# Who multiplies the attention's exponentials by the reciprocal of their sum: ScalarE in four activations instead of VectorE in one

## The chip, the core and the metric

The program runs on one core of a Trainium2 chip. The core has five engines that work side by side, each through its own queue in order: TensorE (PE in the profile; its weight loads are PEld), VectorE (DVE), ScalarE (ACT), GpSimd (POOL) and SyncE (SP). They hand work to each other through semaphores. The metric is the device time of one execution in microseconds (us); before the change the median of three runs is 3113.2 us (3110.53 to 3113.94).

## What is computed

One decoder layer for 1024 prompt tokens (with 16 meta tokens in front) and 32 sample tokens:

```python
z = x @ w_in                       # pool channels | q | k | v | two gates
A = pool_mixer(z); B = sliding_window_attention(z)
x = LN(alpha*x + (sigmoid(g1)*(A @ w_up_pool) + sigmoid(g2)*(B @ w_up_attn)) @ w_out)
x = LN(alpha*x + peer(x))          # per token 8 heads x 16 experts, rows u and v gathered
```

The attention has 8 query heads on 2 key heads; a block of 128 queries sees 256 keys, and each row is a softmax with a sink in it:

```python
m = maximum(max(s, -1), sink); e = exp(s - m)
p = e / (sum(e, -1) + exp(sink - m))
```

The change is about the division in the last line. `peer` is the bulk of the work: for each of 128 tokens of a block it gathers 128 expert rows of 8 KB (u and v of 1024 floats each), takes the dot product of u with the token, a gelu and a gate weight, and sums the weighted v rows.

## The kernel before, in words

The prompt is cut into groups of 1, 2, 2 and 3 blocks of 128 tokens. While the experts of one group are gathered and summed, the dense part (projections, attention, merge, norm, queries, retrieval of expert numbers) of the next group runs in the gaps. So group 0 stands alone at the start, and the attention of groups 1, 2 and 3 runs inside the expert loop.

The expert loop takes slots in batches of two (128 tokens, one expert each per slot). For a batch: POOL issues the indirect gathers into ring tiles (L845); DVE makes the dot products (L1379); ACT makes gelu (L876), the weight (L879) and, for slots that PE sums, a diagonal matrix of it (L890); PE multiplies that with the v rows and accumulates (L1100). Other slots are summed by DVE (L1390). A ring tile is free for the next gather once PE or DVE has read its v row; POOL waits for that.

The order on each engine is written out by a planner. Every piece of work is a generator that yields its due time, counted in expert batches; `interleave` merges them, and each engine executes its list in that order, waiting on semaphores. `Clock.attention(i, f)` gives the due time of step f of pass i of a group's attention. A pass is one block and one key head (4 query heads); the groups have 2, 4, 4 and 6 passes. The steps of one pass, with their due fractions:

- 0.02 PE: scores (L1179). 0.23 DVE: scale and add bias (L1535; for the first block L1530 to L1533). 0.28 DVE: row maximum (L1538 to L1543), then signal `max_ready`.
- ACT just behind that (0.28, in group 0 0.37): four Exp of 128x256, one per head, each giving its row sum (L972), and one Exp for the sinks (L974); signal `exp_done`.
- 0.47 DVE: add the sink term (L1546), reciprocal (L1548), multiply all four heads in one instruction of 128x1024 (L1550); signal `p_ready`.
- 0.51 PE: eight transposes of the probabilities (L1189), after `p_ready`. 0.71 ACT: copy to SBUF (L979). 0.76 PE: times v (L1197). 0.96 ACT: copy out (L983).

ACT also evacuates the projections (gates with Tanh, L961) and makes the Exp of the gate softmax (L914), each at its own due time. The sample tokens have an attention of their own, which the change does not touch.

Of the kernel before, what the change touches and what calls it, by code (L numbers as in the profile page):

```python
# [9 lines left out]
ALU = mybir.AluOpType  # L10
# [3 lines left out]
P = 128  # L14
# [15 lines left out]
HPK = 4  # L30
# [87 lines left out]
def first_col(g):  # L118

    return SAMP if g <= WITH else 0  # L120
# [22 lines left out]
def pass0(g):  # L143
    return 2 * FIRST[g]
# [353 lines left out]
def layer_kernel(nc, xT, w_a, w_q, uv, table, sinks, sink_rows, w_mix, pool_scale,  # L498
# [3 lines left out]
    with ExitStack() as ctx:  # L502
        def sb(name, shape, dt=F32):
            return ctx.enter_context(nc.sbuf_tensor(name, shape, dt))

        def sem(name):
            return ctx.enter_context(nc.semaphore(name))
# [21 lines left out]
        aden = sb("aden", [P, 2, 4])  # L529
# [82 lines left out]
        pool_ready = sem("pool_ready")  # L612
        mix_done, mix_evac = sem("mix_done"), sem("mix_evac")
        score_ready, max_ready, exp_done = sem("score_ready"), sem("max_ready"), sem("exp_done")
        p_ready, pt_ready, pt_evac = sem("p_ready"), sem("pt_ready"), sem("pt_evac")
        o_ready, o_evac = sem("o_ready"), sem("o_evac")
        sq_ready, s_score, s_max, s_exp, s_p = sem("sq_ready"), sem("s_score"), sem("s_max"), sem("s_exp"), sem("s_p")
# [77 lines left out]
        def score_of(i, g):  # L695

            return acc[:, :] if g == 0 and i == 1 else wide[0][:, :]

        def probs(i, g):
            return S2 if g == 0 and i == 1 else S  # L700
# [150 lines left out]
        def _(act):  # L851
            copy = ACT.Copy
# [111 lines left out]
            def attention(g, i):  # L964
                t = CLOCKS[g]
                k = pass0(g) + i
                b, kv = divmod(i, 2)
                yield t.attention(i, 0.28 if g else 0.37) + 0.01
                act.wait_ge(max_ready, k + 1)
                for h in range(HPK):  # L970
                    s = probs(i, g)[:, h * 256:(h + 1) * 256]
                    nc.scalar.activation(s, s, ACT.Exp, bias=anm[:, i % 2, h:h + 1],  # L972
                                         accum_out=aden[:, i % 2, h:h + 1])
                nc.scalar.activation(ads[:, i % 2, :], ads[:, i % 2, :], ACT.Exp).then_inc(exp_done, 1)  # L974
                yield t.attention(i, 0.71)
                act.wait_ge(pt_ready, k + 1)
                if k:
                    act.wait_ge(o_ready, k)
                nc.scalar.activation(PT, wide[1][:, :], copy).then_inc(pt_evac, 1)  # L979
                yield t.attention(i, 0.96)  # L980
                act.wait_ge(o_ready, k + 1)
                rows = slice(HD * kv, HD * kv + HD)
                nc.scalar.activation(qT[rows, :, first_col(g) + b * P:first_col(g) + (b + 1) * P],  # L983
                                     wide[0][rows, 0:512].rearrange("p (c n) -> p c n", c=4), copy)\
                    .then_inc(o_evac, 1)
# [78 lines left out]
            for g in range(GROUPS):  # L1064
                parts += [projections(g), mix(g), norm1(g), x1_transposes(g), queries(g), scores(g)]
                parts += [attention(g, i) for i in range(passes(g))]
# [292 lines left out]
        def _(dve):  # L1359
            V = nc.vector  # L1360

            def fence():
                dve.drain()  # L1363
# [153 lines left out]
            def attention(g, i):  # L1517
                t = CLOCKS[g]
                k = pass0(g) + i
                b, kv = divmod(i, 2)  # L1520
                s, sc = probs(i, g), score_of(i, g)
                bi = bias[:, 4 * kv:4 * kv + 4, :].rearrange("p h j -> p (h j)")
                mx, nm, sk, den = amx[:, i % 2, :], anm[:, i % 2, :], ads[:, i % 2, :], aden[:, i % 2, :]
                yield t.attention(i, 0.23)
                dve.wait_ge(score_ready, k + 1)
                if g == 0 and b == 0:
                    s4 = s.rearrange("p (h j) -> p h j", h=HPK)
                    r4 = sc.rearrange("p (h j) -> p h j", h=HPK)
                    b4 = bias[:, 4 * kv:4 * kv + 4, :]
                    V.memset(s4[:, :, META:P], NEG)  # L1530
                    V.scalar_tensor_tensor(s4[:, :, 0:META], r4[:, :, 0:META], SCALE, b4[:, :, P - META:P],
                                           ALU.mult, ALU.add)
                    V.scalar_tensor_tensor(s4[:, :, P:], r4[:, :, P:], SCALE, b4[:, :, P:], ALU.mult, ALU.add)  # L1533
                else:
                    V.scalar_tensor_tensor(s, sc, SCALE, bi, ALU.mult, ALU.add)  # L1535
                fence()
                yield t.attention(i, 0.28)
                V.tensor_reduce(mx, s.rearrange("p (h j) -> p h j", h=HPK), AX.X, ALU.max)  # L1538
                fence()
                V.tensor_tensor(mx, mx, sink[:, 4 * kv:4 * kv + 4], ALU.max)  # L1540
                fence()
                V.tensor_scalar(nm, mx, -1.0, None, ALU.mult)
                V.tensor_tensor(sk, sink[:, 4 * kv:4 * kv + 4], mx, ALU.subtract).then_inc(max_ready, 1)  # L1543
                yield t.attention(i, 0.47)
                dve.wait_ge(exp_done, k + 1)
                V.tensor_tensor(den, den, sk, ALU.add)  # L1546
                fence()
                V.reciprocal(den, den)  # L1548
                fence()
                V.tensor_tensor(s.rearrange("p (h j) -> p h j", h=HPK), s.rearrange("p (h j) -> p h j", h=HPK),  # L1550
                                den.unsqueeze(2).to_broadcast([P, HPK, 256]), ALU.mult).then_inc(p_ready, 1)

            def carry(g):
                t = CLOCKS[g]
# [240 lines left out]
            for g in range(GROUPS):  # L1795
                parts += [pool_windows(g), carry(g), merge(g), norm1(g)]
                parts += [attention(g, i) for i in range(passes(g))]
# [96 lines left out]
```

## Time and profile before

| | |
|---|---|
| median of three runs | 3113.2 us |
| the profiled execution | 3117.73 us, span 3115.9 us |
| busy in the span | PE 85%, DVE 74%, POOL 40%, ACT 31% |
| moved by DMA | 1255 MB, mean 403 GB/s |

The profiled execution is 4.5 us above the median of the runs; all times of instructions are from it, in us from the start of its span. A line of the timeline gives start, duration, engine, line, operation, and in brackets how long the engine had been idle before it and what ended that. PE's busy time is modelled from pipelined matmuls.

### The profile page before, as it was taken

The page shows a single profiled execution, that of the slowest core. Times are in us where ns is not written, and L with a number is a line of the kernel's source. Part 1 is how long each engine was busy: PE and PEld are TensorE (multiplying, and loading weights), DVE is VectorE, ACT ScalarE, POOL GpSimd, SP SyncE. Part 2 cuts the span into 40 slices and gives each one's busy share as a digit, 9 for nine tenths or more (in the row PEclk, how much of TensorE's full clock was granted, in tenths as well). Part 3 has the DMA queues.
Part 4 walks back from the last instruction along what each step waited for, and adds up shares of the span by engine and source line. Part 5 has one row for each costly group of instructions (what it writes and reads, how often), then busy time and mean ns, then how long its engine had stood idle before and what let it go on. Part 6 is the DMA issues. An engine that isn't in the chain of part 4 may idle for free.

```text
span 3115.9 us, 31174 instructions
## 1 busy us (share of the span) xinstructions
PE 2639.8 (85%) x8204; PEld 1433.9 (46%) x8204; DVE 2295.4 (74%) x4977; ACT 960.8 (31%) x3104; POOL 1255.6 (40%) x1060
## 2 busy tenths in 40 slices
PE   8879999999998888999999879889877776676675
PEld 7866676555544544544444436434332222222222
DVE  2478777888866676888887676788887877666666
ACT  2134414333332232332444221433322323222222
POOL 0123334343443434334344444434544444544542
PEclk9899999999999999999999999999999999889888
DMA  8999999999999999999999999999999999999996
GB/s 276 243 418 409 381 415 419 419 419 419 420 420 418 417 408 412 408 403 414 382 401 376 415 420 419 421 420 419 421 421 422 421 421 422 421 422 422 420 421 268
DMA packets 203656, 1255.16 MB, mean 403 GB/s; under 512 B 31101, under 2 KB 34765, under 8 KB 67921
## 3 DMA queue, kind: packets, MB, share of 16 engines
q0 software_dynamic: 152064, 1107.36, 86.2%
q1 hardware_dynamic: 48656, 139.92, 12.5%
q10 hardware_dynamic: 2760, 5.88, 0.5%
q8 instruction: 69, 1.13, 0.1%
q14 instruction: 107, 0.87, 0.1%
HBM read 1247.39 MB, written 5.79 MB: 402 GB/s over the span
## 4 chain that ended last, share of the span: by engine, by line
DMA 43%; PE 35%; DVE 14%; issue 4%; ACT 2%; DVEq 1%; POOL 1%; ACTq 0%; POOLq 0%
DMA ring<-in_uv,idx 37%; PE acc L1100 16%; PE wide L1081 11%; DVE ring L1379 6%; DMA wring<-in_uv,idx 3%; PE wide L1298 3%; DMA wring<-in_w_q 2%; DVE acc_v L1390 1%; PE wide L1269 1%; DVEq L1363 1%; PE wide L1197 1%; DMA bias<-in_uv,idx 1%; DMA wring<-in_w_a 1%; POOL ring L845 1%; PE wide L1179 1%
## 5 line engine op out<-in xcount | busy, mean ns | idle before, releaser
L845 POOL DMA_INDIRECT ring<-in_uv,idx x906 | 1071.8, 1183 | 1557.3 <-PE acc L1100 1024.5
L1100 PE MATMUL acc<-ring,diag 128*128 128x512 f32 (+1 forms) x2808 | 1372.0, 630 | 274.1 <-ACT diag L890 259.2
L1379 DVE CUSTOM_DVE_ANT_0 ring<-ring,xb 128x1024 f32<-128x1024 f32 x906 | 1095.6, 1224 | 460.4 <-DMA ring<-in_uv,idx 424.5
L1100 PEld LDWEIGHTS acc<-ring,diag 128*128 128x128 f32 (+1 forms) x2808 | 539.3, 199 | 976.5 <-issue 958.7
L876 ACT ACTIVATE hgelu<-hdot 128x2 f32<-128x2 f32 x528 | 107.2, 203 | 1716.8 <-DVE hdot L1379 1716.3
L1081 PE MATMUL wide<-xm,wring 128*128 128x256 f32 (+5 forms) x2352 | 606.8, 407 | 22.8 <-DMA wring<-in_w_q 21.9
L1081 PEld LDWEIGHTS wide<-xm,wring 128*128 128x128 f32 x2352 | 426.9, 196 | 216.4 <-issue 108.1
L890 ACT ACTIVATE diag<-ident,hw 128x128 f32<-128x128 f32 x813 | 293.7, 396 | 45.6 <-PE acc L1100 3.3
L1390 DVE SCALAR_TENSOR_TENSOR acc_v<-ring,hw,acc_v 128x1024 f32<-128x1024 f32 x204 | 262.1, 1285 | 36.6 <-ACT hw L879 16.3
L879 ACT ACTIVATE hw<-hgelu,gate 128x1 f32<-128x1 f32 x1056 | 254.1, 287 | 39.3 <-issue 3.5
L1298 PE MATMUL wide<-wring,big 128*128 128x256 f32 (+1 forms) x536 | 124.8, 379 | 0.0
L1269 PE MATMUL wide<-inner,wring 128*128 128x256 f32 (+3 forms) x432 | 113.9, 415 | 5.0 <-DMA wring<-in_w_a 5.0
L1298 PEld LDWEIGHTS wide<-wring,big 128*128 128x128 f32 (+1 forms) x536 | 95.2, 180 | 33.9 <-issue 18.6
L1100 PE MATMUL acc<-bias,diag 128*128 128x512 f32 (+1 forms) x148 | 74.6, 628 | 36.5 <-ACT diag L890 36.5
L1100 PE MATMUL acc<-att,diag 128*128 128x512 f32 (+1 forms) x128 | 70.9, 682 | 39.9 <-ACT diag L890 35.6
L1269 PEld LDWEIGHTS wide<-inner,wring 128*128 128x128 f32 x432 | 80.3, 195 | 44.4 <-issue 22.8
L1100 PE MATMUL acc<-xm,diag 128*128 128x512 f32 x100 | 54.7, 674 | 43.3 <-ACT diag L890 43.3
L1379 DVE DVE_READ_ACCUMULATOR2_ANT hdot<- 128x1 f32 x1056 | 86.4, 82 | 0.0
L845 POOL DMA_INDIRECT bias<-in_uv,idx x40 | 50.7, 1268 | 65.5 <-PE acc L1100 53.6
L845 POOL DMA_INDIRECT att<-in_uv,idx x32 | 41.7, 1302 | 76.0 <-PE acc L1100 67.4
L1348 PE MATMUL wide<-wring,qyT 128*128 128x128 f32 x256 | 45.7, 305 | 25.3 <-ACT qyT L1047 25.3
L1379 DVE CUSTOM_DVE_ANT_0 bias<-bias,xb 128x1024 f32<-128x1024 f32 x40 | 49.1, 1227 | 21.6 <-DMA bias<-in_uv,idx 19.6
(242 smaller groups left out, 2001.5 us busy)
## 6 DMA issues: line engine op xcount, KB each, us to landing
wring<-in_w_a SPq DMA_DIRECT2D x141, 512.0 KB, 7.9
wring<-in_w_q SPq DMA_DIRECT2D x64, 576.0 KB, 8.1
ring<-in_uv,idx POOLq DMA_INDIRECT x906, 20.8
ring<-in_w_a SPq DMA_DIRECT2D x27, 512.0 KB, 7.5
out_y_prompt<-xb ACTq DMA_DIRECT2D x7, 512.0 KB, 8.6
att<-in_ln_g SPq DMA_DIRECT2D x4, 512.0 KB, 11.9
att<-in_ln_b SPq DMA_DIRECT2D x4, 512.0 KB, 15.3
xm<-in_xT SPq DMA_DIRECT2D x1, 1536.0 KB, 10.8
```

The costliest lines, as they stand in the source:

```text
L845: pool.indirect_dma_start(slot(s), None, uv, bass.IndirectOffsetOnAxis(ap=idx[:, n % LISTS, j:j + 1], axis=0))\
L876: nc.scalar.activation(hgelu[:, k, :], hdot[:, k, :], ACT.Gelu)
L879: w = nc.scalar.activation(hw[:, k, j:j + 1], hgelu[:, k, j:j + 1], copy, scale=gate[:, n % LISTS, at + j:at + j + 1])
L890: nc.scalar.activation(diag[:, r % DIAGS, 0:width], eye[:, :], copy, scale=hw[:, k, j:j + 1]).then_inc(diag_done, 1)
L1081: m = mm(ps[:, c0:cols(g)], w[:, c, :], x_of(g)[:, c, c0:], start=(c == 0), stop=(c == DC - 1))
L1100: k = mm(acc[0:width, c * 512:(c + 1) * 512], diag[:, r % DIAGS, 0:width], slot(s)[:, D + c * 512:D + (c + 1) * 512], start=(s == first), ...
L1179: m = mm(score_of(i, g)[:, c * 256:(c + 1) * 256], qT[rows, c, first_col(g) + b * P:first_col(g) + (b + 1) * P], kT[rows, b * P:b * P + 2 ...
L1269: m = mm(ps[:, c0:cz], w[:, w0 + c, :], src[:, c, l0:lz], start=(c == 0), stop=(c == 3))
L1298: m = mm(ps, gates(g, 2 * ((k % 2) * 4 + c))[:, a:a + rows], w[:, c, :], start=(k % 2 == 0 and c == 0), stop=(k % 2 == 1 and c == 3))
L1348: m = mm(ps[:, b * P:(b + 1) * P], qyT[:, k % 2, first_col(g) + b * P:first_col(g) + (b + 1) * P], keys, start=True, stop=True)
L1379: V.tensor_tensor_reduce(u, u, x, 1.0, 0.0, ALU.mult, ALU.add, hdot[:, k, j:j + 1])\
L1390: V.scalar_tensor_tensor(acc_v[:, :], slot(s)[:, D:2 * D], hw[:, m % SMALL, BATCH - 1:BATCH], acc_v[:, :], ALU.mult, ALU.add).then_inc(vsl ...
```

## The change

A new semaphore `den_ready` is signalled by DVE's reciprocal. The broadcast multiplication on DVE goes. ACT gets four activations of 128x256 (Copy with a scale per partition, in place, one per head), due 0.01 batches behind DVE's step, and the last of them signals `p_ready`.

```diff
                 nc.scalar.activation(ads[:, i % 2, :], ads[:, i % 2, :], ACT.Exp).then_inc(exp_done, 1)
+                yield t.attention(i, 0.47) + 0.01
+                act.wait_ge(den_ready, k + 1)
+                for h in range(HPK):
+                    s = probs(i, g)[:, h * 256:(h + 1) * 256]
+                    m = nc.scalar.activation(s, s, copy, scale=aden[:, i % 2, h:h + 1])
+                m.then_inc(p_ready, 1)
                 yield t.attention(i, 0.71)
...
                 V.tensor_tensor(den, den, sk, ALU.add)
                 fence()
-                V.reciprocal(den, den)
-                fence()
-                V.tensor_tensor(s.rearrange("p (h j) -> p h j", h=HPK), s.rearrange("p (h j) -> p h j", h=HPK),
-                                den.unsqueeze(2).to_broadcast([P, HPK, 256]), ALU.mult).then_inc(p_ready, 1)
+                V.reciprocal(den, den).then_inc(den_ready, 1)
```

## Rows read from the trace of the kernel before

**Rows 1.** The page's slices: GB/s of DMA in 40 equal parts of the span.
```profile
GB/s 276 243 418 409 381 415 419 419 419 419 420 420 418 417 408 412 408 403 414 382 401 376 415 420 419 421 420 419 421 421 422 421 421 422 421 422 422 420 421 268
```

**Rows 2.** Stretches: length, busy PE, PEld, DVE, ACT, POOL, granted clock, DMA share, GB/s.
```profile
318.00:350.00 32.00, 30.20 (x112) 19.35 (x111) 26.66 (x55) 12.24 (x35) 11.04 (x10) 1.00 0.98 390
350.00:385.00 35.00, 35.00 (x126) 22.68 (x127) 26.60 (x47) 18.36 (x53) 16.27 (x12) 1.00 0.97 372
744.00:940.00 196.00, 184.34 (x554) 100.22 (x552) 150.10 (x322) 77.20 (x233) 79.39 (x71) 0.98 1.01 420
1610.00:1645.00 35.00, 35.00 (x99) 17.24 (x98) 32.04 (x95) 16.84 (x47) 15.47 (x12) 1.00 1.00 403
1645.00:1682.00 37.00, 34.32 (x93) 16.77 (x92) 25.05 (x46) 16.77 (x44) 14.04 (x12) 0.95 0.92 362
```

**Rows 3.** Waits in 1500 to 1725 us: total, times, longest.
```profile
POOL ring L845 <- PE acc L1100: 115.7, 43, 8.1
DVE att L1535 <- PE wide L1179: 18.4, 5, 9.1
```

**Rows 4.** Instructions of lines L1550 and L979: durations in ns (min/median/max).
```profile
L1550 DVE TENSOR_TENSOR att<-att,aden x15: 1224/1224/1275, 55.9 to 1693.6; 128x1024 f32<-128x1024 f32 x15
L979 ACT ACTIVATE att<-wide x16: 1001/1006/1025, 61.2 to 1701.5; 128x1024 f32<-128x1024 f32 x16
```

**Rows 5.** Timeline, ACT: one of a pass's four Exp, and what follows it.
```profile
264.40 0.49 ACT L972 ACTIVATE att<-att,anm 128x256 f32<-128x256 f32 x1
264.80 0.18 ACT L972 ACTIVATION_READ_ACCUMULATOR att<-att,anm 128x1 f32 x1
264.89 0.49 ACT L972 ACTIVATE att<-att,anm 128x256 f32<-128x256 f32 x1
```

**Rows 6.** Timeline of the start: group 0, its second pass and PE's first transposes.
```profile
56.87 0.26 ACT L961 ACTIVATE big<-wide 128x128 f32<-128x128 f32 x1
57.32 0.18 DVE L1548 RECIPROCAL aden<-aden 128x4 f32<-128x4 f32 x1
60.01 0.91 PEld L1189 LDWEIGHTS wide<-ident,att 128*128 128x128 f32 x8
```

**Rows 7.** Timeline: multiplication and transposes, first pass of group 1, third of group 3.
```profile
267.65 1.23 DVE L1550 TENSOR_TENSOR att<-att,aden 128x1024 f32<-128x1024 f32 x1
272.06 1.01 PEld L1189 LDWEIGHTS wide<-ident,att 128*128 128x128 f32 x8
...
1584.78 1.27 DVE L1550 TENSOR_TENSOR att<-att,aden 128x1024 f32<-128x1024 f32 x1
1589.56 0.14 PEld L1189 LDWEIGHTS wide<-ident,att 128*128 128x128 f32 x1
```

**Rows 8.** Timeline: third and fourth pass of group 1.
```profile
330.57 1.09 PE L1189 MATMUL wide<-ident,att 128*128 128x128 f32 x8 [1.52 <-DVE att L1550]
335.39 3.67 PE L1100 MATMUL acc<-ring,diag 128*128 128x512 f32 x8 [0.28 <-ACT diag L890]
...
359.37 0.23 ACT L914 ACTIVATE gate<-gate 128x32 f32<-128x32 f32 x1
359.87 0.14 PEld L1189 LDWEIGHTS wide<-ident,att 128*128 128x128 f32 x1 [0.24 <-issue]
```

**Rows 9.** Timeline: fourth, fifth and sixth pass of group 3.
```profile
1622.50 0.69 ACT L890 ACTIVATE diag<-ident,hw 128x128 f32<-128x128 f32 x2
1623.97 0.14 PEld L1189 LDWEIGHTS wide<-ident,att 128*128 128x128 f32 x1
...
1658.38 0.23 ACT L914 ACTIVATE gate<-gate 128x32 f32<-128x32 f32 x1
1658.81 1.09 PE L1189 MATMUL wide<-ident,att 128*128 128x128 f32 x8 [2.68 <-DVE att L1550]
...
1694.04 0.69 ACT L890 ACTIVATE diag<-ident,hw 128x128 f32<-128x128 f32 x2
1695.02 0.14 PEld L1189 LDWEIGHTS wide<-ident,att 128*128 128x128 f32 x1 [0.24 <-DVE att L1550]
```

**Rows 10.** Timeline, PE: eight expert matmuls behind a wait, and eight without one.
```profile
1513.22 5.35 PE L1100 MATMUL acc<-ring,diag 128*128 128x512 f32 x8 [2.08 <-ACT diag L890]
1625.17 3.60 PE L1100 MATMUL acc<-ring,diag 128*128 128x512 f32 x8
```

More of the change, by code:

```diff
@@ L614, in layer_kernel @@
         score_ready, max_ready, exp_done = sem("score_ready"), sem("max_ready"), sem("exp_done")
+        den_ready = sem("den_ready")
         p_ready, pt_ready, pt_evac = sem("p_ready"), sem("pt_ready"), sem("pt_evac")
```

## The prediction

> **What bounds the kernel now.** I read the slices first, because they show which stages can answer to a change at all. The reader is to see a plateau of about 420 GB/s with a few dents [rows 1]: at the start, in the fifth slice (group 1's attention) and in slices 18 to 22 (group 3's attention in the last three). Where DMA moves 420 GB/s, the gathers of expert rows set the pace and no engine's microsecond is worth anything. Then I read the stretches [rows 2]. Group 2's attention, 744 to 940, runs at 420 GB/s although DVE is busy for 150 of 196 us: a saved DVE instruction there buys nothing, and a late PE costs nothing as long as gathers are queued. In the dents DMA gets less, 372 GB/s in 350 to 385 and 362 in 1645 to 1682, and there PE is busy for 35.00 of 35.00 and 34.32 of 37.00 us, DVE for 26.60 and 25.05. Last the waits [rows 3]: in group 3's attention POOL waits 115.7 us for PE to release ring tiles (43 times), and DVE itself waits 18.4 us for PE's scores (5 times). So in the two dents PE sets the pace, ACT and DVE feed it, and the DVE that the change relieves stands still for PE once in nearly every pass. What counts is when PE gets `p_ready`.
>
> **What is removed.** 16 passes times one multiplication of 1.224 us [rows 4] is 19.6 us of DVE work. By the stretches 4 of the 16 lie in group 2, where DMA is the bound, and 2 in group 0. The other 10 are 12.2 us. What they free runs mostly into DVE's next wait for scores. One place is visible where PE waits for a product of DVE's next dots: the 0.28 us at 335.39 [rows 8]. There DVE starts 1.2 us earlier, and I count 0.28 us of gain.
>
> **What is added.** Per pass four Copy activations of 128x256 with a scale per partition, in place. The trace has none of these. The nearest row is the Exp of the same tile and size: 0.49 us, and the next instruction starts 0.40 us after it (264.40 to 264.80) [rows 5]. I take 0.49 + 3 x 0.40 = 1.69 us. Above, 0.49 apart as the Exp are with their accumulator reads between, it is 4 x 0.49 = 1.96 us; below, as a quarter of the 128x1024 copy each [rows 4], it is 1.0 us. The price of one pass on the free path: the reciprocal's hand-over to PE takes 0.03 + 1.69 us in place of 0.07 + 1.22, so +0.43 us (from -0.26 to +0.70). I expect no activation table load from a Copy: the copy of L979 stands in its line with one form and no load [rows 4].
>
> The trace's 1.69 against 1.224 agrees in sign with a rule of the Trainium skill, page "ScalarE: Activation LUTs", section "Rules for kernel authors": multiplications belong on VectorE and not on ScalarE. If the whole excess of 0.47 us per pass lay on the path in all 16 passes, that rule alone would make 7.5 us; by the rows below most passes hide it and a few pay more than it, for a reason the rule doesn't name.
>
> **The new place in ACT's order.** ACT is in order, and the new activations come behind everything due earlier: the gelu, weights and diagonals of the current batch, and a gate softmax where one is due just before. Queued behind them are the next batch's gelu and diagonals and gate evacuations. The next batch's dots come on DVE behind the reciprocal, take two instructions of 1.2 us, and now start 1.2 us earlier, so ACT's 1.69 us mostly fit beside them; the release of weights to DVE's sums is as before. So the cost is at the transposes, pass by pass.
>
> In group 0 the second reciprocal ends at 57.50; ACT does the first pass's scaling from about 56.9, then the evacuation that stood at 56.87, then the second scaling until about 60.4. PE's transposes of the first pass start at 60.01 [rows 6] with their data there since about 58.6, the second pass's come later still, and the delayed evacuation, two PSUM banks ahead of its next writer, is done by about 58.8. I count 0; without that slack it would cost at most the two scalings, 3.4 us.
>
> In the 14 other passes the time from the end of the multiplication to PE's transposes is the slack. In the first of group 1 it is 272.06 - 268.88 = 3.18 us, in the third of group 3 1589.56 - 1586.05 = 3.51 us [rows 7]; nine passes have 1.5 us or more and ACT free soon enough, and hide the change. Five don't, by the formula (end of what is ahead on ACT, less 0.1 overlap, plus 1.69, plus 0.06 hand-over):
>
> - Group 1, third pass: PE already waits 1.52 us for the multiplication [rows 8]. ACT is free. +0.43.
> - Group 1, fourth: a gate Exp ends at 359.60, so 359.50 + 1.75 = 361.25 against 359.87 [rows 8]. +1.38.
> - Group 3, fourth: two diagonals end at 1623.19, so 1624.84 against 1623.97 [rows 9]. +0.87.
> - Group 3, fifth: a gate Exp ends at 1658.61, so 1660.26 against 1658.81, where PE already waited 2.68 [rows 9]. +1.45.
> - Group 3, sixth: two diagonals end at 1694.73, so 1696.38 against 1695.02 [rows 9]. +1.36.
>
> Together 5.49, less the 0.28 of gain: +5.2 us. All five lie in the dents, where PE releases the tiles that the gathers wait for, so I count them whole. With 1.96 us of scaling they make 5.49 + 5 x 0.27 = 6.8; with 1.0 us 5.49 - 5 x 0.69 = 2.0. Against the profiled execution this is 3117.73 + 5.2 = 3122.9; that execution stands 4.5 us above the median of the runs, so on the scale of the median it is 3113.2 + 5.2 = 3118.4 us.
>
> **Rivals.**
>
> *Hidden after all.* In 350 to 385 and 1610 to 1645 the DMA share is still 0.97 and 1.00 [rows 2]: with gathers queued, a tile released 1 us later need not leave DMA idle. Against it: GB/s are 372 and 403 there, not 420, and a PE that is never idle can't catch up before the dent ends. Then only part of the sum is left: 3113 to 3115, taken as 3114.
>
> *PE's clock falls behind the longer waits.* Behind a wait of 2.08 us eight matmuls took 5.35 us, without one 3.60 [rows 10], and the granted clock of a stretch with such waits is 0.95 instead of 1.00 [rows 2]; of its two levels, 1.2 and 2.4 GHz, PE then runs some microseconds at the lower. After the wait of 1.52 us the next eight show nothing of it (3.67) [rows 8]. The third pass of group 1 would come to 1.95 us, and the sixth of group 3 gets a new wait of 1.4. One such fall costs 1.75 us: with two, 5.2 + 3.5 = 8.7, so 3122.
>
> *Faster: DVE is the limit of the attention passes.* The place is DVE's queue between reciprocal and next dots: each of the ten passes in the dents gives the next dots, and with them gelu, diagonals and tiles, 1.22 us earlier. Price -12.2 us, so 3101 if all of it comes through. It decides once PE waits for diagonals more often than for `p_ready`. For it: DVE is busy for 32.04 of 35.00 us in 1610 to 1645 [rows 2], more than in any other stretch listed. Against it: PE is busy for 35.00 in the same stretch, and DVE waits for PE's scores [rows 3].
>
> **How the numbers follow.** Chances: the forecast 0.50, hidden 0.27, clock 0.13, faster 0.10. A run can tell about 0.2%, 6.2 us, from no change, so faster means under 3107.0 and slower over 3119.4. Of the forecast's 0.50, whose own spread is 3115 to 3121, 0.17 lie above 3119.4; the clock's 0.13 lie above it wholly. Slower is 0.30. Of the faster case 0.08 lie below 3107.0, as half of its gain is enough. The rest, 0.62, is the same. The range goes from 3108, a little of DVE's relief coming through, to 3124, the upper price of the scaling (6.8) with two falls of the clock (3.5).
>
> **What would show it.** In the changed profile: L1550 gone, a line of 64 Copy activations of 128x256 with 0.49 us each, 0.40 apart, no table load of their own; PE's transposes waiting on ACT, by 2.0 us in group 1's third pass, 4.1 in group 3's fifth, 1.4 in its sixth; GB/s a little lower in the same dents and unchanged at 420 in group 2. The steps are wrong if the transposes start at their old distances from the reciprocal, or if such waits appear and the GB/s of the dents don't fall. The prediction is wrong as a whole if PE's waits for diagonals in the dents shrink by more than its waits for `p_ready` grow, or if ACT's new waits for the reciprocal hold up its evacuations so that PE waits for a PSUM bank.

## The result, and the profile after

The changed kernel takes 3119.37 us (median of 12 runs, 3117.59 to 3122.0) against 3112.12 of before (12 runs, 3109.28 to 3114.39): ratio 1.0024, 95% interval 1.0017 to 1.0031, so 7.3 us slower. The forecast was 3118.4 us with a range of 3108 to 3124. It stood on 3113.2 for the kernel before, which came out 1.1 us lower here, so the difference was forecast as 5.2 us and missed by 2.1. The forecast drew the line between the same and slower at 3119.4; the result lies on it. The profiled execution of after took 3120.08 us, close to its median; that of before lies 5.6 us above its own. The two profiles are therefore only 2.4 us apart, and places in them are compared by their waits, not by their ends.

The slices answer to [rows 1], the stretches to [rows 2].

```profile
GB/s 280 246 413 411 371 418 420 419 419 419 420 419 420 416 412 411 402 411 417 378 399 359 412 420 420 421 420 419 420 422 421 421 422 422 422 421 422 421 419 276
```

```profile
318.00:350.00 32.00, 30.04 (x112) 19.70 (x112) 25.62 (x54) 14.05 (x39) 11.20 (x10) 1.00 0.95 378
350.00:385.00 35.00, 34.20 (x122) 21.71 (x121) 25.00 (x46) 20.04 (x57) 14.65 (x12) 1.00 0.97 371
744.00:940.00 196.00, 182.04 (x552) 98.85 (x551) 144.84 (x317) 83.07 (x248) 74.22 (x71) 0.99 1.01 420
1610.00:1645.00 35.00, 34.62 (x97) 16.82 (x96) 30.28 (x93) 18.44 (x51) 14.79 (x12) 1.00 1.00 400
1645.00:1682.00 37.00, 32.88 (x88) 16.45 (x87) 23.84 (x44) 18.37 (x48) 13.81 (x12) 0.95 0.86 334
```

The dents of groups 1 and 3 are deeper (390 to 378, 362 to 334 GB/s), group 2 stays at 420. The GB/s of one such stretch are a rough sign, though: late_dve and late_dve2 below, which keep VectorE in the five late passes and wait there as the kernel before does, moved 345 and 348 GB/s in 1645 to 1682. VectorE is relieved (32.04 to 30.28 us in 1610 to 1645), but PE is not busier for it: it works less in the same time (34.32 to 32.88 in 1645 to 1682).

What the new activations cost, and who waits for them, over the whole span (durations in ns; waits in us, times):

```profile
L980 ACT ACTIVATE att<-att,aden x60: 491/493/508, 55.4 to 1697.0; 128x256 f32<-128x256 f32 x60
L980 ACT ACTIVATE ring<-ring,aden x4: 502/506/507, 57.2 to 58.4; 128x256 f32<-128x256 f32 x4
  PEld wide L1196: 13.5, 6
  PE wide L1196: 9.7, 5
```

PE's transposes (L1196, before L1189) now wait for ScalarE 9.7 us in five passes; before they waited 4.2 us in two. In 1500 to 1725 the waits that answer to [rows 3] grew too:

```profile
POOL ring L846 <- PE acc L1107: 123.5, 40, 8.5
DVE att L1542 <- PE wide L1186: 23.5, 5, 9.1
PE wide L1196 <- ACT att L980: 7.0, 3, 4.1
```

The timeline of the five passes, answering to [rows 8] and [rows 9]: third and fourth pass of group 1, fourth, fifth and sixth of group 3. The reader is to see what ends on ACT just before the four activations, and that the transposes start 0.05 to 0.06 us behind them.

```profile
328.90 1.70 ACT L980 ACTIVATE att<-att,aden 128x256 f32<-128x256 f32 x4 [0.83 <-DVE aden L1555]
330.66 1.09 PE L1196 MATMUL wide<-ident,att 128*128 128x128 f32 x8 [1.96 <-ACT att L980]
...
358.95 0.23 ACT L915 ACTIVATE gate<-gate 128x32 f32<-128x32 f32 x1
359.08 1.69 ACT L980 ACTIVATE att<-att,aden 128x256 f32<-128x256 f32 x4
360.83 1.09 PE L1196 MATMUL wide<-ident,att 128*128 128x128 f32 x8 [0.80 <-ACT att L980]
...
1621.79 0.69 ACT L891 ACTIVATE diag<-ident,hw 128x128 f32<-128x128 f32 x2
1622.39 1.69 ACT L980 ACTIVATE att<-att,aden 128x256 f32<-128x256 f32 x4
1624.13 1.09 PE L1196 MATMUL wide<-ident,att 128*128 128x128 f32 x8 [0.38 <-ACT att L980]
...
1658.26 0.23 ACT L915 ACTIVATE gate<-gate 128x32 f32<-128x32 f32 x1
1658.40 1.69 ACT L980 ACTIVATE att<-att,aden 128x256 f32<-128x256 f32 x4
1660.14 1.97 PE L1196 MATMUL wide<-ident,att 128*128 128x128 f32 x8 [4.12 <-ACT att L980]
...
1695.24 0.69 ACT L891 ACTIVATE diag<-ident,hw 128x128 f32<-128x128 f32 x2
1695.84 1.69 ACT L980 ACTIVATE att<-att,aden 128x256 f32<-128x256 f32 x4
1697.58 1.97 PE L1196 MATMUL wide<-ident,att 128*128 128x128 f32 x8 [2.47 <-ACT att L980]
```

In the fifth and sixth pass of group 3 the transposes themselves take 1.97 us, not 1.04 to 1.09, nearly twice as long. PE's clock is at the lower of its two levels, 1.2 GHz, in part of this stretch (the granted clock of 1645 to 1682 us is 0.95). More rows of PE around them, for [rows 10]:

```profile
1691.44 3.67 PE L1107 MATMUL acc<-ring,diag 128*128 128x512 f32 x8 [2.13 <-DVE xb L1449]
1699.34 4.38 PE L1107 MATMUL acc<-ring,diag 128*128 128x512 f32 x8
```

A pass that hides the change is the first of group 1, answering to the first pair of [rows 7]: the tile is ready at 269.85, PE comes at 271.70.

```profile
268.16 1.69 ACT L980 ACTIVATE att<-att,aden 128x256 f32<-128x256 f32 x4
271.70 1.01 PEld L1196 LDWEIGHTS wide<-ident,att 128*128 128x128 f32 x8
```

And the start, answering to [rows 6]: both tiles of group 0 are scaled by 58.87, the first transposes wait for nothing.

```profile
55.42 1.69 ACT L980 ACTIVATE att<-att,aden 128x256 f32<-128x256 f32 x4
57.17 1.70 ACT L980 ACTIVATE ring<-ring,aden 128x256 f32<-128x256 f32 x4
58.56 0.91 PEld L1196 LDWEIGHTS wide<-ident,att 128*128 128x128 f32 x8
```

### The profile page after: what moved, and what is told of

Its sections match the earlier page's. It is cut to its first block, busy times and chain, and to the rows that moved or that the text cites. A ratio compares the mean times of both kernels' runs of the same rounds, so it can differ in the third digit from the quotient of the medians.

```text
span 3118.2 us, 31206 instructions
## 1 busy us (share of the span) xinstructions
PE 2637.9 (85%) x8204; PEld 1431.6 (46%) x8204; DVE 2276.9 (73%) x4961; ACT 985.7 (32%) x3168; POOL 1242.3 (40%) x1060
## 4 chain that ended last, share of the span: by engine, by line
DMA 43%; PE 34%; DVE 14%; issue 4%; ACT 3%; DVEq 1%; POOL 1%; ACTq 0%; POOLq 0%
DMA ring<-in_uv,idx 37%; PE acc L1107 15%; PE wide L1088 10%; DVE ring L1386 6%; PE wide L1305 3%; DMA wring<-in_uv,idx 3%; DMA wring<-in_w_q 2%; DVE acc_v L1397 2%; PE wide L1276 1%; DVEq L1370 1%; PE wide L1204 1%; DMA xb<-in_uv,idx 1%; DMA bias<-in_uv,idx 1%; POOL ring L846 1%; PE wide L1186 1%
## 5 line engine op out<-in xcount | busy, mean ns | idle before, releaser
L846 POOL DMA_INDIRECT ring<-in_uv,idx x906 | 1060.2, 1170 | 1573.8 <-PE acc L1107 1059.8
```

What stands on the lines that cost most here:

```text
L846: pool.indirect_dma_start(slot(s), None, uv, bass.IndirectOffsetOnAxis(ap=idx[:, n % LISTS, j:j + 1], axis=0))\
```

## The experiments

Two stretches of PE's timeline move less between executions than whole runs do and serve as a yardstick below: A, from the first scores of group 1 to its pool mix (before 258.77 to 375.29 us), and B, from the first transposes of group 3 to its pool mix (before 1520.99 to 1715.56). Both are read as starts of PE instructions, in one profiled execution each, so they have no interval; where two executions of one kernel were read, B agrees within 0.4 us:

```
                    A (us)   to before   B (us)   to before   whole run, to before
before              116.52               194.57
after               117.46     +0.94     199.46     +4.89      +7.3
late_act            117.45     +0.93     199.15     +4.58      +7.5
g1_act              117.46     +0.94     194.57      0.00      +3.1
g3_act              116.53     +0.01     199.28     +4.71      +4.4
late_dve, again     116.52      0.00     194.94     +0.37      +2.2, +0.3
soft_late           116.45     -0.07     198.04     +3.47      +4.7
fill                119.28     +2.76     197.14     +2.57      +4.7
no_mult             115.20     -1.32     190.29     -4.28      -2.8
early_dve, again    116.90     +0.38     190.16     -4.41      -1.9, -0.3
early_act, again    115.52     -1.00     190.35     -4.22      -3.7
                    115.51     -1.01     189.95     -4.62      -5.3
```

Each was timed beside the kernel before on the same chip; times are differences to before, from the ratio and its interval times 3113 us.

**Which passes carry the loss.** Four mixtures of the two kernels, by the number k of the pass over all groups (0 to 15); the late five are 4, 5, 13, 14 and 15.

```diff
+ON_ACT = (4, 5, 13, 14, 15)        # late_act; late_dve: the other eleven;
+                                   # g3_act: (13, 14, 15); g1_act: (4, 5)
...
+                if k in ON_ACT:
                     V.reciprocal(den, den).then_inc(den_ready, 1)
+                else:
+                    V.reciprocal(den, den)
+                    fence()
+                    V.tensor_tensor(...).then_inc(p_ready, 1)   # as before
```

late_act, expected: 

> The reverse: ScalarE multiplies in only these five passes, VectorE in the other eleven. Theory: the whole loss, +7 us (waits 0.4 + 0.8 + 0.4 + 1.4 + 2.4 = 5.4 and 1.8 from the lower clock behind the last one). Spread over all passes: 5 of 16, +2.3 us.

late_dve, expected: 

> The multiplication is back on VectorE in the five passes whose transposes waited for ScalarE (third and fourth of group 1, fourth to sixth of group 3); the other eleven stay on ScalarE. Theory (all of the loss lies in the wait for the scaled tile in these five): the time of before, 0 us within +/-1.5, the waits of PE's transposes back at 1.5 and 2.7 us. Rival (ScalarE's 1.7 us delay gelu and diagonals or evacuations in every pass): 11 of 16 of the loss stays, +5 us. Rival (VectorE's relief is worth something where nothing waits for ScalarE): below before, down to -4 us.

g3_act, expected: 

> ScalarE multiplies in only the fourth to sixth pass of group 3. Theory: waits 0.4 + 1.4 + 2.4 and 1.8 of clock, +6 us, GB/s of 1645 to 1720 us down as in the changed kernel (334 and 368 against 362 and 376). If group 1 carries as much as it waits for, this is less, +4 us.

g1_act, expected: 

> ScalarE multiplies in only the third and fourth pass of group 1. Theory with every wait counted whole: +1.2 us (0.4 + 0.8). Rival (DMA share is 0.95 to 0.98 there, so the late tiles are made up): 0 us.

Measured: late_act 1.0024 (1.0015 to 1.0033), +7.5 us, the whole loss with 5 of 16 passes. late_dve 1.0007 (0.9998 to 1.0016), +2.2 us with an interval that left 0 and +5 open. g3_act 1.0014 (1.0006 to 1.0023), +4.4; g1_act 1.0010 (1.0001 to 1.0018), +3.1. So both groups count, and together they make the whole. That group 1's late tiles are made up is spoken against, but only just: by time its share lies within 0.3 to 5.6 us; stretch A itself is 0.94 longer. g3_act moved 344 and 352 GB/s in 1645 to 1682 and 1682 to 1720; that alone says little, as late_dve, with VectorE in these passes, moved 345 and 389. Over groups 1 to 3 late_act has the changed kernel's waits for the scaled tile, 9.7 us in five; those for diagonals hardly differ (76.7 us before, 76.1 in the changed kernel, 78.7 here):

```profile
PE acc L1111 <- ACT diag L894: 78.7, 48, 5.1
PE wide L1200 <- ACT att L984: 9.7, 5, 4.1
```

Again, as late_dve2, expected: 

> The kernel with VectorE in the five late passes once more, as its first interval (-0.6 to +5 us) left open whether the eleven other passes cost anything. Theory: 0 to +1 us. If they do, +2 us or more again.

Measured: 1.0001 (0.9992 to 1.0010), +0.3 us, the transposes' waits as before:

```profile
PE wide L1200 <- DVE att L1564: 4.2, 2, 2.7
```

Eleven passes on ScalarE cost nothing that the times of these runs can tell (the two intervals hold -0.6 to +5.0 and -2.5 to +3.1 us): ScalarE's time as such is free there as far as is known, and so is VectorE's. Stretch B has 0.37 us more. It lies between the first and the second pass of group 3 (35.00 us from transposes to transposes, before 34.63), and no_mult below, where ScalarE does nothing new, has it too (35.01); so it isn't ScalarE's time.

**What stands ahead on ScalarE.** soft_late changes one number of the changed kernel:

```diff
-                    yield at + (0.01 if k else 1.2)     # ScalarE's Exp of the gate softmax
+                    yield at + (0.6 if k else 1.2)
```

Expected: 

> The changed kernel with one number of the plan changed: the gate softmax's Exp on ScalarE is due 0.6 batches after VectorE's half and not 0.01, so that it and its table load come behind the new scaling in the three passes where they stood ahead. Theory (PE waits for what stands ahead on ScalarE): the transposes' waits become 0 in the fourth pass of group 1 (0.8) and in the fourth of group 3 (0.4), 3.0 in the fifth (4.1); -2.3 us against the changed kernel, +5 against before. Rival (the scaling's own 1.7 us is the cost, whatever stands ahead): no change, +7.

Measured: 1.0015 (1.0006 to 1.0024), +4.7 us, 2.8 less than the changed kernel. In the fourth pass of group 1 the Exp and its table load now come behind, and PE's weight load waits 0.24 us:

```profile
356.98 1.70 ACT L980 ACTIVATE att<-att,aden 128x256 f32<-128x256 f32 x4
358.89 0.14 PEld L1196 LDWEIGHTS wide<-ident,att 128*128 128x128 f32 x1 [0.24 <-ACT att L980]
359.82 1.28 ACT L915 ACT_TABLE_LOAD   x1
```

The fourth pass of group 3 waits for nothing, the fifth 3.12 us and not 4.12, the sixth, which had diagonals and no softmax ahead, 2.46 as in the changed kernel: the waits went where the theory put them. The difference of the two times (1.0024 and 1.0015) is inside their intervals; stretches A and B are 1.0 and 1.4 us shorter than the changed kernel's.

**The clock.** fill gives PE idle work in the two longest waits of the changed kernel:

```diff
                 yield t.attention(i, 0.51)
-                pe.wait_ge(p_ready, k + 1)
                 if k:
                     pe.wait_ge(pt_evac, k)
+                for _ in range({14: 14, 15: 8}.get(k, 0)):
+                    mm(wide[1][:, 0:P], ident[:, :], ident[:, :], start=True, stop=True)
+                pe.wait_ge(p_ready, k + 1)
```

Expected: 

> The changed kernel with idle work for PE in the two longest waits: before the transposes of the fifth and sixth pass of group 3, PE makes 14 and 8 products of the identity with itself, about 3.2 and 1.9 us, that are overwritten. It waits as long for ScalarE as before. Theory (the waits of 4.1 and 2.5 us also lower PE's clock): the transposes take 0.9 to 1.1 us and not 1.97, the work behind them 1.8 us less in each pass; together -3.6 us against the changed kernel, +3.7 against before. Without an effect of the clock on the end: no change, +7.

Measured: 1.0015 (1.0006 to 1.0024), +4.7 us. PE's rows in the fifth pass, then those of the sixth:

```profile
1652.69 3.29 PE L1193 MATMUL wide<-ident 128*128 128x128 f32 x28
1656.98 1.09 PE L1198 MATMUL wide<-ident,att 128*128 128x128 f32 x8 [1.00 <-ACT att L980]
...
1693.71 1.04 PE L1198 MATMUL wide<-ident,att 128*128 128x128 f32 x8
1694.59 3.60 PE L1107 MATMUL acc<-ring,diag 128*128 128x512 f32 x8
```

The transposes take 1.04 to 1.09 again, the eight expert matmuls 3.60 and not 4.38, and the granted clock of 1645 to 1682 is 1.00 and not 0.95. ScalarE is as late with its tile as in the changed kernel, yet stretch B is 2.3 us shorter, and in time 2.8 us come back, with the same reserve as for soft_late. So a wait of PE is followed by slow work, and that slow work reaches stretch B. It does not follow that 2.8 us of the change's loss are the clock. Of the 2.3 us, 1.6 come from the fifth pass, where PE takes 3.51 us from the transposes' start to the next expert matmuls (1656.98 to 1660.49) and 5.07 in the changed kernel; but the kernel before takes 5.21 there (1658.81 to 1664.02), so this fall of the clock is no part of the loss. The other 0.8 come from the sixth pass, where the transposes and the eight matmuls behind them save 1.7, but the eight ahead of them ran slowly in this execution (5.37 us, 3.67 in the changed kernel). (The edit touches group 3 alone. Stretch A of this execution is 1.8 us longer than the changed kernel's because the wait in group 1's third pass came to 2.05 us and not 1.96, and the granted clock of 318 to 350 to 0.95 and not 1.00: the fall that the prediction feared there.)

**No multiplication at all.** no_mult leaves the multiplication out, so its output is not the layer's, and the expert rows that it gathers may be others (as many gathers into the ring as before, 906):

```diff
-                V.reciprocal(den, den)
-                fence()
-                V.tensor_tensor(...).then_inc(p_ready, 1)
+                V.reciprocal(den, den).then_inc(p_ready, 1)
```

Expected: 

> Nobody multiplies: the multiplication is left out, VectorE's reciprocal signals p_ready, the probabilities stay unscaled. It is the kernel before with VectorE relieved in full and p_ready 1.3 us earlier in every pass. Theory (only the passes where PE waits for p_ready count, and what the wait does to the clock): 1.3 in the third pass of group 1, 1.3 in the fifth of group 3 and up to 1.8 of clock there, so -3 to -4.5 us against before. Rival (VectorE's 1.3 us per pass delays the next dots and tiles, ten passes in the dents): -12 us.

Measured: 0.9991 (0.9983 to 1.0000), -2.8 us. PE's wait in the fifth pass of group 3 is 1.38 us, before 2.68 [rows 9], and the granted clock of 1645 to 1682 is 1.00:

```profile
1654.97 1.09 PE L1189 MATMUL wide<-ident,att 128*128 128x128 f32 x8 [1.38 <-DVE aden L1548]
```

The rival's -12 us is refuted: 19.6 us less work on VectorE, with nothing added anywhere, are worth about 3.

**Earlier in the plan.** early_dve moves VectorE's step in the kernel before, early_act both halves of it in the changed one:

```diff
-                yield t.attention(i, 0.47)                            # VectorE
+                yield t.attention(i, 0.47) - (0.35 if g else 0)
...
-                yield t.attention(i, 0.47) + 0.01                     # ScalarE, early_act alone
+                yield t.attention(i, 0.47) + 0.01 - (0.35 if g else 0)
```

early_dve, expected: 

> The kernel before (VectorE multiplies) with VectorE's step 0.47 due 0.35 batches earlier in groups 1 to 3, so that its sum, reciprocal and multiplication stand ahead of a retrieval step in the third pass of group 1 and of a sum of 1.28 us in the fifth of group 3. Theory (p_ready is what these passes wait for): waits of 1.5 and 2.7 us fall to about 0 and 1.2, and the clock stays up; -3 to -4 us against before, faster than both. Rival (the work that it is moved ahead of is then as late): 0 us.

Again, as early_dve2, expected: 

> The kernel before with step 0.47 of VectorE 0.35 batches earlier once more, as its first interval (-5.6 to +1.9 us) holds both 0 and the theory's -3. Theory: -2 to -4 us; rival: 0.

Measured: 0.9994 (0.9982 to 1.0006) and 0.9999 (0.9990 to 1.0008): -1.9 and -0.3 us. The transposes wait for nothing any more in both groups, and stretch B is 4.4 us shorter, but the gain at the end is smaller than the theory gave, and zero isn't excluded. A miss in size: most of what stretch B gained doesn't show at the end, and where it went wasn't found.

early_act, expected: 

> The changed kernel with both halves of step 0.47 due 0.35 batches earlier in groups 1 to 3: VectorE's sum and reciprocal and ScalarE's four activations. ScalarE does as much as in the changed kernel. Theory (only PE's wait for the scaled tile costs): the waits fall from 9.7 us to under 3, the clock stays up, the loss of 7 goes to 0 to +2 us against before. Rival (ScalarE's 27 us of new work cost by what they push back there: diagonals, evacuations): +5 to +7 as in the changed kernel.

Again, as early_act2, expected: 

> The version with ScalarE's multiplication due 0.35 batches earlier once more, on its own beside the kernel before, as its first result (-3.7 us, interval -6.5 to -0.9) is below what the theory gave (0 to +2). If VectorE's relief is worth something once PE waits for nothing here: -2 to -5 us again. If the first was chance: 0 to +2.

Measured: 0.9988 (0.9979 to 0.9997) and 0.9983 (0.9974 to 0.9992): 3108.99 and 3108.57 us, 3.7 and 5.3 us under before. ScalarE does the same 64 activations as in the changed kernel, with medians of 494 and 506 ns. In the two passes that cost most they now end before PE comes, or just as it does, and the gate softmax follows them:

```profile
1654.49 1.71 ACT L980 ACTIVATE att<-att,aden 128x256 f32<-128x256 f32 x4
1656.25 0.14 PEld L1196 LDWEIGHTS wide<-ident,att 128*128 128x128 f32 x1 [0.28 <-ACT att L980]
1659.05 1.28 ACT L915 ACT_TABLE_LOAD   x1
...
1687.53 1.71 ACT L980 ACTIVATE att<-att,aden 128x256 f32<-128x256 f32 x4
1691.07 0.15 PEld L1196 LDWEIGHTS wide<-ident,att 128*128 128x128 f32 x1 [0.52 <-issue]
```

The dents fill up, answering to [rows 2] again:

```profile
350.00:385.00 35.00, 35.00 (x125) 22.43 (x125) 25.39 (x46) 20.04 (x57) 15.34 (x12) 1.00 0.99 384
1645.00:1682.00 37.00, 37.00 (x106) 18.47 (x106) 27.75 (x50) 18.62 (x49) 15.16 (x13) 1.00 0.94 384
```

PE's waits for the scaled tile are 1.0 us in all, where the changed kernel has 9.7. So the change's loss was its place in the plan and not ScalarE's time, and the version with ScalarE's multiplication and the earlier due time beats both kernels. (It moves VectorE's half of the step as well; what that gives without ScalarE is early_dve, where 0 isn't excluded.) Stretch B is as short as in early_dve; stretch A is 1.0 us shorter, where early_dve lost 0.4. Whether that is all by which it ends ahead of early_dve is open, as their intervals overlap.

## Why the prediction was right

*What bounds.* The dents and the plateau behaved as read: group 2 at 420 GB/s in both kernels, the loss in groups 1 and 3. That group 2 and group 0 cost nothing that can be told is shown by late_dve and late_dve2, which have all their passes on ScalarE.

*What is removed* was put at a gain of 0.28 us. That wait went: at 335.03 PE's expert matmuls start without one. no_mult shows that the rest had little to give.

*What is added* was right: activations of 0.493 us, 1.69 us for four, no table load in their line. A formula of the Trainium skill, page "ScalarE: Activation LUTs", section "What ACT_TABLE_LOAD costs" (about 280 ns + 0.833 ns per element with one pointer operand, 93 ns of overlap), gives 0.493 + 3 x 0.40 = 1.69 as an estimate, and the trace agrees. The rule of that page of the Trainium skill, section "Rules for kernel authors", that sends a multiplication to VectorE is about time per element, and there the trace agrees: 1.69 us on ScalarE against 1.22. It doesn't settle the kernel's time: early_act has the multiplication on ScalarE and is faster than the kernel before.

*The five passes* were the right five, which late_act and late_dve2 show by time and not only by rows; the sum over them came near the result partly by luck. In group 1 the forecast was 0.43 + 1.38 less 0.28, so 1.5 us; stretch A grew by 0.94. In group 3 it was 0.87 + 1.45 + 1.36, so 3.7; stretch B grew by 4.58 with the three passes alone (late_act), and by 0.37 more in the changed kernel, as in late_dve. PE's waits behind this, of after less those of before, are 0.44, 0.80, 0.38, 1.44 and 2.47 us. Together A and B grew by 5.8 us; forecast were 5.2, and the runs say 7.3 with an interval of 5.3 to 9.6. What lies between 5.8 and 7.3 is within what the runs leave open.

The 5.2 has two errors that nearly cancel. The first is in the formula's other side: in the fourth pass of group 1 and the fourth and sixth of group 3 it sets the tile against the start of PE's first weight load (359.87, 1623.97 and 1695.02), and that load ran 0.33 to 0.43 us ahead of the first transpose. The rows of before:

```profile
360.30 1.04 PE L1189 MATMUL wide<-ident,att 128*128 128x128 f32 x8
...
1624.30 1.04 PE L1189 MATMUL wide<-ident,att 128*128 128x128 f32 x8
...
1690.24 5.37 PE L1100 MATMUL acc<-ring,diag 128*128 128x512 f32 x8 [2.13 <-DVE xb L1442]
1695.45 1.04 PE L1189 MATMUL wide<-ident,att 128*128 128x128 f32 x8
```

Where the tile is late, weight load and transpose start together behind it (360.82 and 360.83 us after the change). Against the transposes the three prices would be 0.95, 0.54 and 0.93 and not 1.38, 0.87 and 1.36: the sum is 1.2 us too high.

*The clock* is the second error and the term that was mis-sized: the forecast set it at nothing and held it apart as a rival of 0.13. In the sixth pass of group 3, from the transposes' start to the end of the eight matmuls behind them, PE takes 6.14 us in the changed kernel (1697.58 to 1703.72), 4.47 before (1695.45 to 1699.92) and 4.48 in fill (1693.71 to 1698.19). So 1.7 us stand where the forecast had nothing. The fall itself isn't new. Before, PE ran slowly one step earlier: the eight matmuls ahead of these transposes took 5.37 us behind a wait of 2.13, after the change 3.67 behind the same wait. What was won there was lost at once: PE came earlier and waited for ScalarE's tile, 2.47 us where the forecast had 1.36, and then ran slowly behind that wait. From the start of the eight matmuls ahead to the end of the eight behind, the pass grew by 2.6 us (9.68 to 12.28) with 1.36 forecast; this alone makes the 1.2 by which B exceeded its forecast, as the other differences cancel. In the fifth pass the fall of the clock was there before the change too and added nothing (5.21 and 5.07 us from the transposes to the next expert matmuls).

*Rivals.* Hidden after all: refuted, late_act shows the whole sum at the end. Faster through VectorE's relief: refuted for the change as it stands, as no_mult with all of the relief gains 2.8 and not 12. The clock: half of it came. Of the two falls that this rival counted the sixth pass of group 3 had one and the third of group 1, with a wait of 1.96 us, none; 5.2 and one fall of 1.75 make 7.0, and 7.3 were measured. The signs of being wrong as a whole stayed away: from 255 to 1730 us PE's waits for diagonals went from 76.7 to 76.1 us, those for the tile from 4.2 to 9.7, and ScalarE stood only 1.0 us for the reciprocal.

## What to carry to other kernels

An engine's free time is no price: ScalarE was busy 31%, and its 1.7 us per pass cost nothing that could be told in eleven passes and all of 7 us in five, because of when PE came for the tile, when the reciprocal was there, and what stood ahead in ScalarE's queue. For a step moved to another in-order engine, look in each pass at when the consumer comes (the matmul, not the weight load that runs ahead of it), when the producer's inputs are there, and what is due on the new engine just before; then give the step a new due time there, as the version due 0.35 batches earlier did, 4 to 5 us below the kernel before. Where TensorE sets the pace, count a wait for its length and for the clock behind it.

## What the runs showed of the hardware

The same wait of 2.13 us at the same place (before the expert matmuls ahead of group 3's sixth pass) was followed by eight matmuls in 5.37 us in 6 of 14 profiled executions and in 3.67 in 8, and the two executions of early_act differ in it. The length of a wait does not decide it: in group 2, soft_late has slow matmuls behind 1.90 us and g1_act fast ones behind 2.23, at the same place:

```profile
752.77 5.37 PE L1107 MATMUL acc<-ring,diag 128*128 128x512 f32 x8 [1.90 <-ACT diag L891]
755.64 3.67 PE L1111 MATMUL acc<-ring,diag 128*128 128x512 f32 x8 [2.23 <-ACT diag L894]
```

Behind PE's waits of 2.46 us and more that were read in the attention of groups 1 to 3, up to 5.3, the work was slow at least in part every time. Where PE had products of the identity with itself to make, whose result nobody reads, the work behind ran at the full clock (fill). What decides between the two cases was not found.

Where kernels are the same in stretch B, or the same kernel was profiled twice, it agrees within 0.02 us in two pairs (194.57 twice, 194.93 and 194.94) and within 0.13 and 0.40 in two others (199.15 and 199.28, 190.35 and 189.95), while whole runs of one kernel spread over 5 us and more. For a local change the stretch is the finer measure, except where the clock falls in one execution and not in the other (1.8 us in fill's stretch A), and the end decides what of it stays.
